# Attention outputs turned by SyncE's transposing transfers, and the router's x columns in four column groups

### Which function is being tuned?

```python
proj = rmsnorm(x) @ w_in
o_d = diff_attention(...)                 # 4 heads of width 128, rotary, softmax minus lam * softmax
o_f = forgetting_attention(...)           # 8 heads of width 64, causal, cumulative log-forget bias
x   = x + concat(o_d, o_f) @ w_out
hm  = rmsnorm(x)
g_logits, e_logits = hm @ wg_r, hm @ we_r # 4 groups, 16 experts: the router's 20 columns
# best group, then its best two experts; softmax weights
x   = x + sum over chosen experts of (silu(hm @ w_gate[e]) * (hm @ w_up[e])) @ w_down[e]
return rmsnorm(x)
```

### What does the change do?

SyncE turns tiles 0 to 13 with transposing transfers, eight per tile, from SBUF to SBUF, straight into `OTt`; tiles 14 and 15 stay with TensorE and DVE. The x columns are computed in four groups of 32 columns of the array, each of which sums two of the eight blocks of x; the float32 turning matmul that follows sums the four groups by a stacked identity. The costs in `order_work` change with them, and so does the program order of every engine. Some constants move in SBUF, the identity is loaded ahead of the first x, and four semaphores of the weight copies become two.

```diff
@@ order_work: the costs and dependences from which every engine's program order is made
-                job("SP", ("xt", n, h), 0.5, [("x", n - 1, 4 * h + 3)] * (n >= 1))
-            for k in range(8):
-                job("PE", ("x", n, k), 0.48, [("x", n, k - 1)] * (k >= 1) + [("xt", n, k // 4)] * (k % 4 == 0) + [("back", n - 1)] * (n >= 1 and k == 0), 2 * n + 0.2)
+                job("SP", ("xt", n, h), 0.5, [("x", n - 1, h)] * (n >= 1))
+            for h in range(2):
+                job("PE", ("x", n, h), 0.55, [("x", n, h - 1)] * h + [("xt", n, h)] + [("back", n - 1)] * (n >= 1 and h == 0), 2 * n + 0.2)
...
-        job("PE", ("o", p), 0.65, [("evac", a)] + [("o", p - 1)] * (p >= 1) + [("logit", p - 2)] * (p >= 2), p + 0.5)
-        job("DVE", ("keep_o", p), 0.75, [("o", p)])
+        if p < 14:
+            job("SP", ("o", p), 0.5, [("evac", a)] + [("o", p - 1)] * (p >= 1) + [("logit", p - 2)] * (p >= 2))
+        else:
+            job("PE", ("o", p), 0.65, [("evac", a)] + [("o", p - 1)] * (p >= 1) + [("logit", p - 2)] * (p >= 2), p + 0.5)
+            job("DVE", ("keep_o", p), 0.75, [("o", p)])
...
-                ready[n] = max(done[a] + (20.0 if a[0] in ("wot", "wo") else 6.0 if a[0] in ("xt", "home") else 0.12 if engine[a] != engine[n] else 0.0 if engine[a] == "PE" else 0.06)
+                ready[n] = max(done[a] + (20.0 if a[0] in ("wot", "wo") else 6.0 if a[0] in ("xt", "home") or a[0] == "o" and a[1] < 14 else 0.12 if engine[a] != engine[n] else 0.0 if engine[a] == "PE" else 0.06)
...
@@ the router's weights, 20 columns padded with zeros to 32
-                            step(e.tensor_copy(out=grw, in_=temp[:]))
+                            step(e.memset(grw, 0.0))
+                            step(e.tensor_copy(out=grw[:, :, 0:20], in_=temp[:]))
...
@@ SyncE
+                            def turn_rows(p):
+                                i, q, tk = 7 - p // 2, p % 2, tile_at(p)
+                                e.wait_ge(s["evacuated"], 4 * (p // 2) + 4)
+                                if p >= 2:
+                                    e.wait_ge(hinted, p - 1)
+                                for c in range(8):
+                                    src = OD[:, tk, c * 128:(c + 1) * 128] if c < 4 else OF[i % 2][:, q, (c - 4) * 128:(c - 3) * 128]
+                                    e.dma_start(out=OTt[p % 2][:, c, :], in_=src, transpose=True).then_inc(o_in[p % 2], 16)
...
@@ VectorE, evac and keep_g
-                                    e.wait_ge(o_turned, 2 * (7 - i - 2) + 2)
+                                    for q in range(2):
+                                        e.wait_ge(o_in[q], 128 * (6 - i))
...
-                                e.tensor_copy(out=GT[n % 2][0:20, :], in_=bank[0:20, 0:256]).then_inc(x_kept, 1)
+                                e.tensor_copy(out=GT[n % 2][:], in_=bank[:, 0:256]).then_inc(x_kept, 1)
...
@@ TensorE, project
-                                    e.wait_ge(o_kept, p + 1)
+                                    if p < 14:
+                                        e.wait_ge(o_in[p % 2], 128 * (p // 2 + 1))
+                                    else:
+                                        e.wait_ge(o_kept, p - 13)
...
@@ TensorE, route_x and route_back
-                            def route_x(n, c, bank):
-                                if c % 4 == 0:
-                                    e.wait_ge(xT_in[c // 4], 16 * (n + 1))
-                                mm = e.matmul(out=bank[0:20, 0:256], lhsT=grw[:, c, :], rhs=xT[c // 4][:, c % 4, :], start=(c == 0), stop=(c == 7))
-                                if c % 4 == 3:
-                                    mm.then_inc(x_done, 1)
+                            def route_x(n, h, bank):
+                                e.wait_ge(xT_in[h], 16 * (n + 1 if h else n + 2))
+                                for j in range(4):
+                                    mm = e.matmul(out=bank[32 * j:32 * j + 32, 0:256], lhsT=grw[:, 4 * h + j, :], rhs=xT[h][:, j, :],
+                                                  start=(h == 0), stop=(h == 1))
+                                mm.then_inc(x_done, 1)
...
-                                    mm = e.matmul(out=bank[:, 256 + 20 * q:276 + 20 * q], lhsT=GT[n % 2][0:20, 128 * q:128 * q + 128], rhs=idf[0:20, :],
+                                    mm = e.matmul(out=bank[:, 256 + 20 * q:276 + 20 * q], lhsT=GT[n % 2][:, 128 * q:128 * q + 128], rhs=idf[:],
...
@@ host tables
-        "identf": np.eye(128, 20, dtype=f32),
+        "identf": np.tile(np.eye(32, 20, dtype=f32), (4, 1)),
```

More of the change, by code:

```diff
@@ L143, in order_work @@
             for h in range(2):
-                job("SP", ("xt", n, h), 0.5, [("x", n - 1, 4 * h + 3)] * (n >= 1))
-            for k in range(8):
-                job("PE", ("x", n, k), 0.48, [("x", n, k - 1)] * (k >= 1) + [("xt", n, k // 4)] * (k % 4 == 0) + [("back", n - 1)] * (n >= 1 and k == 0), 2 * n + 0.2)
-            job("DVE", ("keep_g", n), 0.45, [("x", n, 7)] + [("keep_x", n - 1)] * (n >= 1))
+                job("SP", ("xt", n, h), 0.5, [("x", n - 1, h)] * (n >= 1))
+            for h in range(2):
+                job("PE", ("x", n, h), 0.55, [("x", n, h - 1)] * h + [("xt", n, h)] + [("back", n - 1)] * (n >= 1 and h == 0), 2 * n + 0.2)
+            job("DVE", ("keep_g", n), 0.45, [("x", n, 1)] + [("keep_x", n - 1)] * (n >= 1))
             job("PE", ("back", n), 0.7, [("keep_g", n)], 2 * n + 0.1)
             job("DVE", ("keep_x", n), 0.25, [("back", n)])
-        job("PE", ("o", p), 0.65, [("evac", a)] + [("o", p - 1)] * (p >= 1) + [("logit", p - 2)] * (p >= 2), p + 0.5)
-        job("DVE", ("keep_o", p), 0.75, [("o", p)])
+        if p < 14:
[3 more added lines that the diff above has]
+            job("DVE", ("keep_o", p), 0.75, [("o", p)])
         for k in range(8):
-            job("PE", ("project", p, k), 0.45, [("project", p, k - 1)] if k else [("keep_o", p), ("home", p)] + [("wo", 0)] * (p == 0) + [("project", p - 1, 7)] * (p >= 1), p)
+            job("PE", ("project", p, k), 0.45, [("project", p, k - 1)] if k else [("keep_o" if p >= 14 else "o", p), ("home", p)] + [("wo", 0)] * (p == 0) + [("project", p - 1, 7)] * (p >= 1), p)
             if k % 4 == 3:
@@ L314, in build @@
         br_pe = es.enter_context(nc.tensor.register("br_tensor"))
-        turned16 = [sem(es, "turned16_%d" % i) for i in range(4)]
+        turned16 = [sem(es, "turned16_%d" % i) for i in range(2)]
         identb = sb(es, "identb", [128, 128], BF16)
@@ L336, in turn_weights @@
             cols = slice(1024 * part, 1024 * part + 1024)
-            e.dma_start(out=dst[ex * 128:(ex + 1) * 128, cols], in_=w[ex][:, cols]).then_inc(turned16[ex % 4], 16)
+            e.dma_start(out=dst[ex * 128:(ex + 1) * 128, cols], in_=w[ex][:, cols]).then_inc(turned16[ex % 2], 16)
         def x_rows(n):
@@ L725, in build @@
                 rwl = lasting[:, 0:160].rearrange("p (c n) -> p c n", c=8)
[L726 to L729, removed]
+                gT = lasting[:, 640:648]
+                rbb = lasting[:, 648:668]
+                grw = lasting[:, 240:496].rearrange("p (c n) -> p c n", c=8)
+                g3 = lasting[:, 0:240].bitcast(BF16).rearrange("p (c n) -> p c n", c=8)
                 def three_parts(e, step, out, rest):
@@ L1139, in build @@
                     o_turned = sem(c1, "o_turned")
+                    o_in = [sem(c1, "o_in%d" % i) for i in range(2)]
                     o_kept = sem(c1, "o_kept")
@@ L1198, in turned_x @@
                                 e.dma_start(out=xT[h][:].rearrange("p c t -> p (c t)"), in_=xT_d[2 * (7 - n) + h]).then_inc(xT_in[h], 16)
+                            e.dma_start(out=idf[:], in_=identf_d).then_inc(xT_in[0], 16)
                             for job in order["SP"]:
@@ L1207, in _ @@
                                     home(p)
+                                elif kind == "o":
+                                    turn_rows(p)
                                 else:
@@ L1210, in _ @@
                                 if job[0:3] == ("xt", 0, 1):
-                                    e.dma_start(out=idf[:], in_=identf_d).then_inc(const_in, 16)
                                     e.dma_start(out=gbf[:], in_=g_ffn.broadcast_to([128, 1024])).then_inc(const_in, 16)
@@ L1228, in norm @@
                                 if p == 0:
-                                    e.wait_ge(const_in, 16 * 8)
+                                    e.wait_ge(const_in, 16 * 7)
                                 e.wait_ge(rooted, p + 1)
@@ L1267, in _ @@
                                 norm(p)
-                            for i in range(4):
-                                e.wait_ge(turned16[i], 16 * 48)
+                            for i in range(2):
+                                e.wait_ge(turned16[i], 16 * 96)
                             e.wait_ge(xg_zero, 1)
@@ L1359, in keep_o @@
                             def keep_o(p, bank):
```

(14 more changed lines are left out.)

### What does the profiler show before the change?

One profiled execution on the slowest core, in us unless ns is written; L12 is line 12 of the kernel. 1 busy time (PEld: TensorE's weight loads), 2 busy tenths in 40 slices (PEclk: granted clock), 3 DMA queues, 4 the chain that ended last, 5 costly groups with the idle time before them and its releaser, 6 DMA issues. The chain is left out here.

```text
span 1402.0 us, 31999 instructions; the slowest of 8 cores (1376.9 to 1402.0 us)
## 1 busy us (share of the span) xinstructions
PE 1166.1 (83%) x11249; PEld 653.1 (47%) x11249; DVE 713.7 (51%) x1601; ACT 758.7 (54%) x1038; POOL 431.5 (31%) x496
## 2 busy tenths in 40 slices
PE   2599999899999999998999889988739999997300
PEld 1244444566666654444554445444324556665200
DVE  2466674365656565113546366687643333332288
ACT  1244353899999972224999899984111222221132
POOL 0234344111111111112113243444552555564210
PEclk9799999899999999999999999999859999999755
DMA  7555553565566566667677865863155889899497
GB/s 176 155 135 122 136 136 39 80 81 79 74 80 82 72 83 91 89 81 104 140 138 121 153 93 94 151 137 84 46 188 189 268 291 305 278 296 314 142 325 318
DMA packets 70591, 209.04 MB, mean 149 GB/s; under 512 B 11788, under 2 KB 12572, under 8 KB 61856
## 3 DMA queue, kind: packets, MB, share of 16 engines
q0 software_dynamic: 50816, 153.14, 53.1%
q1 hardware_dynamic: 19616, 53.80, 12.3%
HBM read 240.73 MB, written 84.41 MB: 232 GB/s over the span
## 5 line engine op out<-in xcount | busy, mean ns | idle before, releaser
L1286 ACT ACTIVATE s_PTf<-pair 128x1024 bf16<-128x1024 f32 (+1 forms) x288 | 268.8, 1003 | 26.1 <-PE pair L380 13.1
L361 ACT ACTIVATE s_PT<-pair 128x1024 bf16<-128x1024 f32 (+1 forms) x288 | 261.5, 1036 | 5.7 <-PE pair L380 5.2
L380 PE MATMUL pair<-s_QT,s_KT 64*128 64x256 bf16 (+1 forms) x2304 | 226.9, 273 | 22.3 <-ACT s_PTf L1286 13.4
L959 PE MATMUL bank<-s_V,s_PT 128*128 128x129 bf16 x2240 | 177.4, 222 | 6.0 <-DVE s_PT L371 6.0
L959 PEld LDWEIGHTS bank<-s_V,s_PT 128*128 128x128 bf16 x2240 | 128.1, 98 | 64.9 <-issue 64.4
L380 PEld LDWEIGHTS pair<-s_QT,s_KT 64*128 64x128 bf16 x2304 | 75.7, 94 | 121.6 <-issue 87.2
L1556 PE MATMUL bank<-s_Vp,s_PTf 128*128 128x65 bf16 x2240 | 121.2, 197 | 11.2 <-DVE s_PTf L371 5.0
L326 PE MATMUL bank<-s_Oflat,s_hT 128*128 128x512 bf16 x512 | 123.4, 386 | 4.1 <-DVE s_hT L579 4.1
L1556 PEld LDWEIGHTS bank<-s_Vp,s_PTf 128*128 128x128 bf16 x2240 | 87.2, 99 | 72.0 <-issue 71.8
L1751 ACT ACTIVATE s_sg<-pair 128x288 f32<-128x288 f32 (+7 forms) x64 | 28.2, 443 | 126.1 <-PE pair L326 95.0
L1339 DVE TENSOR_TENSOR s_Vp<-s_V,s_eb 128x1040 bf16<-128x1040 bf16 (+1 forms) x80 | 94.7, 1220 | 2.3 <-PEq L782 2.1
(11 more groups left out here) (302 smaller groups left out, 1931.8 us busy)
## 6 DMA issues: line engine op xcount, KB each, us to landing
s_Oflat<-xb SPq DMA_DIRECT2D x36, 512.0 KB, 4.9
wg_scratch<-wg POOLq DMA_DIRECT2D x64, 256.0 KB, 5.3
wu_scratch<-wu POOLq DMA_DIRECT2D x64, 256.0 KB, 5.1
wd_scratch<-wd POOLq DMA_DIRECT2D x64, 256.0 KB, 5.2
s_xT<-xT SPq DMA_DIRECT2D x16, 512.0 KB, 5.9
out<-s_xgT SPq DMA_DIRECT2D x16, 512.0 KB, 9.3
hm_scratch<-s_hmb SPq DMA_DIRECT2D x16, 256.0 KB, 2.3
s_wdb<-ys_scratch POOLq DMA_DIRECT2D x4, 1024.0 KB, 23.2
```

The lines of the kernel that those rows point to most:

```text
L361: e.activation(out=PT[:, g % RING, :].rearrange("p (z n) -> p z n", z=2)[:, :, 0:n], in_=pairs[g % 2][:, :].rearrange("p (z n) -> p z n", ...
L380: mm = e.matmul(out=banks[2 * (g % 2) + z][:, k * 256:(k + 1) * 256 - q0], lhsT=KT[64 * z:64 * z + 64, kb // 8, st["d"], (kb % 8) * 128:(k ...
L959: mm = e.matmul(out=banks[4 + 2 * (u % 2) + z][:, q * 129:(q + 1) * 129], lhsT=PT[:, g % RING, at0:at0 + 128], rhs=V[:, st["kb"] + k, st[" ...
L1286: e.activation(out=PT[:, g % RINGF, :].rearrange("p (z n) -> p z n", z=2)[:, :, 0:n], in_=pairs[g % 2][:, :].rearrange("p (z n) -> p z n", ...
```

### How long did it take before?

| what, on the slowest core | number |
| --- | --- |
| TensorE busy, whole span | 1166.1 us (83%) |
| ScalarE busy, whole span | 758.7 us (54%) |
| DVE busy, whole span | 713.7 us (51%) |
| granted TensorE clock, mean | 0.934 of full speed |
| x columns of the router (L1614), 112 of 128 records, one of them | 393 ns |
| copies of turned tiles (L1363), 16 of them, one of them | 0.68 to 0.69 us |
| forgetting attention's exponentials (L1286) | 288 |
| first and last x column | 665.4 us, 994.7 us |
| start of the chain that ended last, as far as it is followed back | 1034.23 us |

### Faster or slower?

The kernel now needs 4.6% more time.

The changed kernel takes 1475.1 us (median of 4 runs, 1461.7 to 1478.1) against 1408.8 us: a ratio of 1.0456, 95% interval 1.0384 to 1.0528. It is slower by about 64 us. The comparisons here leave out runs in which one die was disturbed, and therefore a ratio can differ from the ratio of two medians.

The account below looks back on a forecast made before the run. ScalarE's exponentials were taken to set the pace, with TensorE nearly full and its backlog behind them. A tail 10 to 17 us shorter, less 4 us for held-up scores, was to bring 1408.8 to about 1397 us, range 1381 to 1418.

Parts of the forecast that it names:

- slower by over 0.5%: Whole kernel: outcome slower than 1408.8 us by over 0.5%, chance 0.20; faster by over 0.5% had 0.58, within 0.5% 0.22.
- ScalarE's exponentials set the pace, and TensorE has hardly any room left: Forgetting attention, 665 to 965 us: ScalarE busy 273.24 us, TensorE 273.69 us; projection and router work piles up behind the exponentials.
- Column groups leave a quarter of the x columns' time and save 21.8 us of TensorE: Router's x columns: eight passes of 3.63 us, 29.0 us, should fall to 7.3 us, saving 21.8 us.
- This and the turning shrink the stretch behind the exponentials by 10 to 17 us: After the last exponential: up to 33 us less TensorE work, about 35 us of backlog, should shorten the tail 10 to 17 us.
- I take off 4 us for that: Forgetting attention: projections waiting for turned tiles stand ahead of scores in TensorE's program order and hold them up, costing 4 us.
- 13 us won, less 4: Whole kernel: 13 us won in the tail less 4 us for held-up scores, given as about 1397 us from 1408.8.
- The rival that I named: Turned tiles land after 12 us, not 6.5; TensorE waits 5.5 us in half of 14, 38 us; about 1434 us.

### Why was the prediction wrong?

I predicted 1397 us, in a range of 1381 to 1418, and gave slower by over 0.5% a chance of 0.20. Measured: 1475.1 us.

The main cause: a tile turned by SyncE takes about 13.6 us (eight transfers of 1.20 us one behind the other and 4.0 us to landing), not the 6.5 us of the schedule, and TensorE's program puts the projection that needs it ahead of attention's scores. TensorE waited 38 to 48 us for turned tiles in the exponentials' stage, ScalarE behind it, and the stage grew from 307.9 to 365.6 us. With the transposing transfers alone, the router's columns as before, it took 361.0 us. With the column groups and 112 transfers that nobody waits for it took 322.8 us, against 321.6 us with the column groups alone. With all of the change in place and three constants of the schedule corrected (a tile holds SyncE 9.8 us and lands 7.0 us later, x lands after 12.0 us) it took 321.0 us. The last 13 us of the loss in this stage are not explained.

Step by step:

- "ScalarE's exponentials set the pace, and TensorE has hardly any room left": right, and it is why TensorE's waits for transfers came back about in full: 47 to 59 us of waits for turned tiles and for x on the eight cores, and 51 to 63 us more of stage.
- Column groups leave a quarter of the x columns' time and save 21.8 us of TensorE: nearly right. A pass went from 3.63 to 1.28 us, 18.8 us for eight.
- This and the turning shrink the stretch behind the exponentials by 10 to 17 us: wrong. With the whole change it was 74.2 us against 73.3. With column groups alone it shrank by 8.1 us, while in the stage ahead, where TensorE now waited 7.5 to 13.5 us for x, it lost 13.7 us; with the schedule's landing time of x raised to 12 us these waits were gone, stage and stretch together won 4.5 us and the kernel stood at 0.9982 of before (0.9938 to 1.0027). I took TensorE's backlog for what sets this stretch and counted only DVE beside it. On one core GpSimd's norms, 8.4 us a tile with one buffer, set the end of this stretch in its place.
- The failed step is the price of projections that wait for a turned tile ahead of the scores: "I take off 4 us for that". It measured 53.1 us of stage with the transposing transfers alone and 57.7 us with the whole change. I took the landing times of plain transfers, 2.3 to 15.1 us, as if a tile were one transfer, and did not ask what eight issues in a row cost SyncE. No row of before had a transposing transfer, but this was a reason for doubt and not for a small number.
- The sum does not close either: 13 us won, less 4, from 1408.8 us is about 1400 us. 1397 us needs 16 us won, near the upper end of my own 10 to 17. Beside the miss this is small.
- The rival that I named, tiles that land after 12 us and make TensorE wait, to about 1434 us, was what happened by its mechanism. Its size was too small: I had 5.5 us in half of the tiles, 38 us, and it was eight waits of up to 15.6 us on core 5, 56 us together, with the gain that was set against them missing too. I gave all of the slower outcomes a chance of 0.20, although nothing in the rows spoke for 6.5 us.

The Trainium skill, page "VectorE: DVE Perf Modes", section "The three transpose paths", puts one 128 x 128 bf16 turn at 390 ns on TensorE and at 1309 ns by the DMA crossbar. This case's trace is near the second: 1.20 us of SyncE for each. On TensorE four took 0.40 us, as they overlap. An estimate by that page's figure, 8 x 1.309 = 10.5 us for a tile if its eight follow one another, would have been enough to doubt the 6.5.

### What carries over to other kernels?

A program order that is fixed from a cost table can turn a cost that is too low into a wait on the busiest engine: 112 transfers that nothing waited for cost the busiest stage 1.2 us, the same transfers 7 us late in front of scores stalled two engines. They are not free elsewhere: in the same queue they held up stores that the next stage needed, 17.6 us. Before moving work to a queue, price one instruction of the new kind, multiply by how many stand in a row, add the landing, and compare this with what the schedule assumes. And a backlog that is taken off one engine is worth only what the next engine leaves, so read the chain through the norms and stores too, and the price of what a now shorter step consumes.

### What did the runs show of the hardware?

- A transposing transfer of a 128 x 128 bf16 block (32 KB, SBUF to SBUF) held SyncE's queue for 1.20 us (1.08 to 2.87), while a plain transfer of 512 KB held it for 0.33 us (0.33 to 0.58). Issued one behind the other, such blocks can move at most 27 GB/s (32,768 bytes in 1.20 us); a tile of eight, 256 KB, took about 13.6 us to its landing, and a plain transfer of 512 KB landed after a median of 6.6 us. The Trainium skill, page "Advanced Engine Details and Errata", section "X-Bar Transpose (TRN2)", says that transposing DMAs on TRN2 are as fast as regular ones. At this size of transfer the trace does not agree, and the measurement decides here.
- Four column groups of 32 columns, float32, run beside one another: 16 records of 256 columns took 3.63 us in one group of 20 columns and 1.28 us in four groups of 32, so 2.8 times and not 4 times as fast.
- A wait of TensorE was followed by a slow stretch. Busy time by stretch in the kernel with column groups alone, core 7, in its wait of 8.68 us for x, behind it and some microseconds later (the stretch; us busy and instructions of TensorE's matmuls, its weight loads, VectorE, ScalarE and GpSimd; granted clock; DMA share; GB/s):

```profile
675.00:682.00 7.00, 0.00 (x0) 0.00 (x0) 0.00 (x0) 0.00 (x0) 0.00 (x0) 0.64 0.91 220
682.70:684.70 2.00, 1.97 (x20) 0.82 (x20) 0.00 (x0) 0.30 (x1) 0.00 (x0) 0.50 0.04 14
690.00:700.00 10.00, 9.18 (x182) 6.11 (x178) 3.34 (x3) 10.00 (x13) 0.00 (x0) 1.00 0.13 36
```

The granted clock is 0.50 behind the wait, the lower of its two levels (1.2 instead of 2.4 GHz), and the eight records of the x columns took 1.08 us instead of 0.64. From 684.7 to 690.0 us TensorE was busy 4.95 us at a granted clock of 0.77, and from 690 us it had 1.00 (2.4 GHz). Over the exponentials' stage of the whole change the granted clock was 0.86 instead of 0.97. No run here separates what the lower clock alone costs in that stage.
